# Every fourth expert value row moved from the TensorE sum in PSUM to a VectorE sum in SBUF

## The edit

The experts 3, 7, 11, ... of each token block are weighted and added by VectorE into `v_sum` in SBUF, and TensorE and ScalarE's diagonals leave them out. The add of expert n stands on VectorE just ahead of the dot of expert n + 1 and waits for its weight. The gather into such a slot waits for VectorE's add. At the end of a phase VectorE adds the two sums.

```diff
+SHARE = 4
...
+    v_sum = [arena[:, 4096:5120], arena[:, 5120:6144]]
...
+    v_added = sem("v_added")
...
+    def by_vector(n):
+
+        return n % SHARE == SHARE - 1
+
+    def by_vector_before(n):
+
+        return n // SHARE
+
+    def by_tensor_before(n):
+
+        return n - n // SHARE
...
             if n >= PAIRS:
-                pool.wait_ge(v_used, n - PAIRS + 1)
+                before = n - PAIRS + 1
+                if by_vector(n - PAIRS):
+                    pool.wait_ge(v_added, by_vector_before(before))
+                else:
+                    pool.wait_ge(v_used, by_tensor_before(before))
...
                 n = phase * NSLOT + i
-                pe.wait_ge(diag_ready, n + 1)
+                if by_vector(n):
+                    continue
+                pe.wait_ge(diag_ready, by_tensor_before(n + 1))
                 for f in range(2):
                     ins = pe.matmul(psF[:, b, f * HALF:(f + 1) * HALF], p_diag[:, n % PAIRS, :],
                                     row_v(n % PAIRS)[:, f * HALF:(f + 1) * HALF],
-                                    start=(i == 0), stop=(i == NSLOT - 1), skip_group_check=True)
+                                    start=(i == 0), stop=(i == NSLOT - 2), skip_group_check=True)
                 ins.then_inc(v_used, 1)
...
                 for s in range(GROUP):
+                    if by_vector(n + s):
+                        continue
                     act.activation(p_diag[:, c + s, :], ident[:], ACT.Copy, scale=p_w[:, c + s:c + s + 1])\
                         .then_inc(diag_ready, 1)
...
-        def norm_sums(b, gate):
+        def norm_sums(b, gate, y):
 
-            link(dve.tensor_tensor(h[:, b, :], psF[:, b, :], gate, ALU.mult))
+            link(dve.tensor_tensor(h[:, b, :], y, gate, ALU.mult))
...
                 c = n % PAIRS
+                if i % SHARE == 0 and n:
+                    add_row(*divmod(n - 1, NSLOT))
                 dve.wait_ge(pair_loaded[c], 16 * (n // PAIRS + 1))
                 dve.scalar_tensor_tensor(row_u(c), row_u(c), 1.0, h[:, b, :], ALU.mult, ALU.mult,
                                          accum_out=p_dots[:, c:c + 1]).then_inc(dot_done, 1)
 
+        def add_row(phase, i):
+
+            n = phase * NSLOT + i
+            c, acc = n % PAIRS, v_sum[phase % TB]
+            dve.wait_ge(w_ready, n + 1)
+            if i == SHARE - 1:
+                ins = dve.tensor_scalar(acc, row_v(c), p_w[:, c:c + 1], None, ALU.mult)
+            else:
+                dve.wait_ge(v_added, by_vector_before(n))
+                ins = dve.scalar_tensor_tensor(acc, row_v(c), p_w[:, c:c + 1], acc, ALU.mult, ALU.add)
+            ins.then_inc(v_added, 1)
+
+        def expert_sums(phase, gate):
+
+            b = phase % TB
+            if phase == 3:
+                add_row(phase, NSLOT - 1)
+            dve.wait_ge(v_added, by_vector_before((phase + 1) * NSLOT))
+            dve.wait_ge(v_used, by_tensor_before((phase + 1) * NSLOT))
+            link(dve.tensor_tensor(h[:, b, :], psF[:, b, :], v_sum[phase % TB], ALU.add))
+            norm_sums(b, gate, h[:, b, :])
...
-            dve.wait_ge(v_used, (b + 1) * NSLOT)
-            norm_sums(b, M_at[:, 0, :])
+            expert_sums(b, M_at[:, 0, :])
...
-            dve.wait_ge(v_used, 3 * NSLOT)
-            norm_sums(0, M_p1[:, 2, :])
+            expert_sums(2, M_p1[:, 2, :])
...
-            dve.wait_ge(v_used, 4 * NSLOT)
-            norm_sums(1, M_p1[:, 2, :])
+            expert_sums(3, M_p1[:, 2, :])
             normalise(1, 5).then_inc(x_done, 1)
```

More of the change, by code:

```diff
@@ L1969, in finish @@
             output_done(dve, st, b)
-            norm_sums(b, M[:, par, 2, :])
+            norm_sums(b, M[:, par, 2, :], psF[:, b, :])
             normalise(b, 0).then_inc(x_ready, 1)
-        def norm_sums(b, gate):
-            link(dve.tensor_tensor(h[:, b, :], psF[:, b, :], gate, ALU.mult))
+        def norm_sums(b, gate, y):
+            link(dve.tensor_tensor(h[:, b, :], y, gate, ALU.mult))
             link(dve.scalar_tensor_tensor(x[:, b, :], x[:, b, :], ALPHA, h[:, b, :], ALU.mult, ALU.add))
@@ L2406, in attend @@
             dve.wait_ge(o_used, 4 * (b + 1))
-            norm_sums(b, M_at[:, 2, :])
+            norm_sums(b, M_at[:, 2, :], psF[:, b, :])
             yield from pause(clock, 32)
```

## The program it belongs to

```python
def peer_ffn(h, w_q, sub_keys, u, v):
    ...
    def chunk(xc):
        q = (xc @ w_q).reshape(PEER_CHUNK, PEER_HEADS, 2, PEER_HALF)
        s = jnp.einsum('thpd,pnd->thpn', q, sub_keys).astype(jnp.float32)
        sv, si = lax.top_k(s, PEER_TOPK)
        ...
        top_s, pos = lax.top_k(cand_s, PEER_TOPK)
        idx = jnp.take_along_axis(cand_i, pos, axis=-1)
        g = jax.nn.softmax(top_s, axis=-1).astype(xc.dtype)
        act = jax.nn.gelu(jnp.einsum('td,thkd->thk', xc, u[idx]), approximate=False)
        return jnp.einsum('thk,thkd->td', g * act, v[idx])
```

## Where the time went without the edit

| what | value |
|---|---|
| time, median of 3 runs | 2898.77 us (2894.86 to 2899.74) |
| the profiled execution's own time | 2900.03 us |
| its span in the trace | 2898.3 us |
| PE busy | 2571.7 us (89%) |
| DVE busy | 1577.7 us (54%) |
| ACT busy | 627.9 us (22%) |
| POOL busy | 683.7 us (24%) |
| DMA in slices 22 to 39 of 40 | busy share 0.9 or more, 398 to 422 GB/s |

### Its profile

How to read it: one execution, slowest core, us unless ns; L and a number is a source line. 1 busy time by engine, 2 the same in 40 slices (tenths; PEclk the granted TensorE clock), 3 DMA queues, 4 the chain that set the end, 5 groups by cost and what they waited for, 6 DMA issues and landing times.

```text
span 2898.3 us, 26617 instructions
## 1 busy us (share of the span) xinstructions
PE 2571.7 (89%) x9807; PEld 1600.3 (55%) x9807; DVE 1577.7 (54%) x3459; ACT 627.9 (22%) x1824; POOL 683.7 (24%) x687
## 2 busy tenths in 40 slices
PE   7999989998999799999899877899878999777776
PEld 5874558855884568748665322554525646232222
DVE  3563135524451536642558895455696565974444
ACT  1001211001000210000133333252333433332222
POOL 1110000100010001100124454233354243543332
PEclk9999999999999999999999999999999999999999
DMA  9994427945893539856589999999999999999997
GB/s 352 352 358 162 176 79 261 347 178 196 290 359 109 189 113 336 321 194 244 208 344 421 421 421 421 413 405 421 421 421 402 421 421 420 421 398 422 421 421 314
DMA packets 255240, 941.45 MB, mean 325 GB/s; under 512 B 19805, under 2 KB 120437, under 8 KB 174214
## 3 DMA queue, kind: packets, MB, share of 16 engines
q0 software_dynamic: 100768, 669.09, 57.0%
q1 hardware_dynamic: 154342, 270.67, 26.2%
HBM read 938.65 MB, written 1.05 MB: 324 GB/s over the span
## 4 chain that ended last, share of the span: by engine, by line
PE 64%; DMA 21%; DVE 9%; ACT 3%; issue 1%; SPq 1%; POOL 1%; DVEq 0%; POOLq 0%
PE psW L921 19%; DMA ring<-in_peer_uv_dram,lamt 19%; PE psF L1222 12%; PE psF L860 11%; PE psW L1302 4%; DVE ring L2324 3%; PE psW L830 2%; PE psW L810 2%; PE psW L1241 2%; PE psW L799 2%; PE psW L841 2%; DMA mring<-in_tail_w_dram 1%; PE psF L896 1%; PE psF L1138 1%; POOL ring L644 1%
## 5 line engine op out<-in xcount | busy, mean ns | idle before, releaser
L1222 PE MATMUL psF<-ring,p_diag 128*128 128x512 f32 x2048 | 957.8, 613 | 222.1 <-ACT p_diag L1604 221.5
L2324 DVE SCALAR_TENSOR_TENSOR ring<-ring,h 128x1024 f32<-128x1024 f32 x512 | 620.6, 1224 | 436.9 <-DMA ring<-in_peer_uv_dram,lamt 434.0
L644 POOL DMA_INDIRECT ring<-in_peer_uv_dram,lamt x512 | 581.6, 1136 | 1035.3 <-PE psF L1222 823.1
L1222 PEld LDWEIGHTS psF<-ring,p_diag 128*128 128x128 f32 x2048 | 379.9, 194 | 745.5 <-issue 391.9
L921 PE MATMUL psW<-hT,ring 128*128 128x256 f32 x2560 | 558.4, 380 | 4.0 <-DMA ring<-in_ffn_w_gu_dram 4.0
L921 PEld LDWEIGHTS psW<-hT,ring 128*128 128x128 f32 x2560 | 487.2, 190 | 79.6 <-issue 10.0
L860 PE MATMUL psF<-ring,arena 128*128 128x512 f32 x704 | 304.2, 593 | 3.2 <-DVE arena L2007 3.0
L860 PEld LDWEIGHTS psF<-ring,arena 128*128 128x128 f32 x704 | 133.4, 190 | 171.7 <-issue 166.5
L1597 ACT ACTIVATE small<-small 128x2 f32<-128x2 f32 x256 | 51.9, 203 | 698.7 <-DVE ring L2324 698.6
L1604 ACT ACTIVATE p_diag<-ident,small 128x128 f32<-128x128 f32 x512 | 177.6, 394 | 8.4
L1489 ACT ACTIVATE arena<-psW 128x256 f32<-128x256 f32 x88 | 33.7, 383 | 609.9 <-PE psW L921 545.9
(11 more groups left out here) (314 smaller groups left out, 2249.5 us busy)
## 6 DMA issues: line engine op xcount, KB each, us to landing
ring<-in_ffn_w_gu_dram SPq DMA_DIRECT2D x88, 1024.0 KB, 8.0
mring<-in_tail_w_dram SPq DMA_DIRECT2D x56, 1024.0 KB
mring<-in_mod_t_dram POOLq DMA_DIRECT2D x43, 1024.0 KB, 7.2
ring<-in_ffn_w_down_dram SPq DMA_DIRECT2D x20, 2048.0 KB, 9.5
ring<-in_conv_w_in_dram SPq DMA_DIRECT2D x12, 2048.0 KB, 7.9
mring<-in_ada_w_dram POOLq DMA_DIRECT2D x22, 1024.0 KB, 7.8
M<-in_mod_t_dram POOLq DMA_DIRECT2D x21, 1024.0 KB, 7.2
mring<-in_cond_w_dram POOLq DMA_DIRECT2D x17, 1024.0 KB, 8.5
```

Of the source, the lines that this page charges most:

```text
L644: pool.indirect_dma_start(out=pair(n % PAIRS), out_offset=None, in_=rows, in_offset=bass.IndirectOffsetOnAxis(ap=s_idx[:, c:c + 1], axis=0 ...
L1222: ins = pe.matmul(psF[:, b, f * HALF:(f + 1) * HALF], p_diag[:, n % PAIRS, :], row_v(n % PAIRS)[:, f * HALF:(f + 1) * HALF], start=(i == 0 ...
L2324: dve.scalar_tensor_tensor(row_u(c), row_u(c), 1.0, h[:, b, :], ALU.mult, ALU.mult, accum_out=p_dots[:, c:c + 1]).then_inc(dot_done, 1)
```

## Expected

The prediction took the gathers, with DMA engines full at 422 GB/s, to bound the kernel where the change acts. From 2898.8 us it added 9 for VectorE's lag and subtracted 4 and 0.5: about 2903 us, range 2893 to 2916.

## Measured

Run time went up by 0.52%.

The changed kernel takes 2913.15 us (median of 4 runs, 2910.83 to 2918.45), the kernel before 2896.93 us in the runs beside it. The ratio on record is 1.0052, with a 95% interval of 1.0041 to 1.0064: slower by about 15 us. (The ratios here are estimates and can differ by up to 0.001 from the quotient of two medians; the medians above differ by 16.2 us.) The runs of each kernel spread over 5 to 8 us. The profiled execution took 2910.83 us with a span of 2909.1 us.

A forecast was written before the change was run, and what follows sets the result against it.

The forecast's parts named there:

- The gathers bound the kernel there, and the 314 us taken from TensorE are no gain: Where the change acts: gathers fill the DMA engines at 422 GB/s, so removing 512 matmuls, about 314 us busy, saves nothing itself.
- In plain stretches the add and its wait fit: Stretches without expert choices: four rows take 9.9 us, VectorE needs 4.9 for dots and 1.2 for the add; nothing changes.
- VectorE falls behind where experts are chosen, and the ends of phases 1 and 2 have nothing in hand: Three expert-choice stretches: VectorE lags about 3, 5 and 2 us; slots already used up ending phases 1 and 2; 9 lost.
- The eight slots hide part of the lag: Expert-choice stretches: the eight gather slots absorb part of VectorE's lag, leaving 9 us lost in all.
- TensorE's relief at the start gives 4 us back: At 1480 to 1520 us TensorE is full, gathers some 4.5 us short; a quarter less row work returns about 4 us.
- The end comes 0.5 us earlier: At the kernel's end, one row's matmuls are swapped for an add and a sum: about 0.5 us less.

## Afterwards

### Why the prediction was right or wrong

The prediction was 2903 us, slower by 4 us, in a range of 2893 to 2916; measured were 2913.15 us, slower by about 15 us (ratio 1.0052). The direction and the mechanism were right, the size was not: that the range holds the result is owed to its width. The main cause is VectorE's time for the adds in the stretches in which it also chooses experts: there it has next to nothing left, falls behind the gathers, frees the slots late, and the DMA engines, which bound this part of the kernel, lose 17.4 us more there than before. (Lost DMA time is the length of a stage times the share by which its rate stays below the full 421.5 GB/s.) With the adds cut to 8 of 1024 columns and their waits and TensorE's smaller share as in the change, the kernel took 2897.44 us (ratio 1.0003), and 2.8 of the 17.4 us were left. With 60 of the 128 adds left, all at the choices, it took 2910.75 us (1.005); with the other 68 alone 2901.04 us (1.0006, no measurable loss).

- **The gathers bound the kernel there, and the 314 us taken from TensorE are no gain.** Right that they are no gain, wrong in the number: TensorE's busy time in these rows fell by 117.8 us (957.8 to 840.0), as the matmuls left took longer. Before and after, a plain stretch of 200 us gathers at 422 GB/s, with TensorE at 148 and at 130 us.
- **In plain stretches the add and its wait fit.** Right. VectorE waited 0.8 us for the weight of a row and then took 1.28 us for the add. The stage from the 416th gather to the last took 235.9 us before and 235.5 us after.
- **VectorE falls behind where experts are chosen, and the ends of phases 1 and 2 have nothing in hand.** Right in kind. This was the term that was mis-sized: 9 us counted, 17.4 us found, and it is the step that failed. The DMA time lost rose by 7.2 us in the choices of phase 0 (0.3 to 7.5), by 5.7 us at the end of phase 1 (3.7 to 9.4) and by 4.5 us at the end of phase 2 (4.0 to 8.5), where 3, 5 and 2 us were forecast (10 in sum, of which 9 were counted, as the slots were to hide part; 26 us of adds less 22.4 us of waits is 3.6 and not 3).
- **Why it came out too small.** All 22.4 us for which VectorE waited for gathers in 1540 to 1750 us were set against the adds as spare time. But the choices begin earlier, at about 1483 us: from 1480 to 1520 us VectorE is now busy for 36.5 of 40 us (27.4 before), so it comes into the counted stretch without a reserve. Nor could the waits be used up: 2.6 us of them stayed, 1.8 us for weights were new, and the add takes 1283 ns and not the 1224 ns of the dot from which it was priced. From 1640 to 1720 us VectorE is busy for 78.0 of 80 us. GpSimd's gather issues took 0.1 us longer each in that stage as well (113.63 to 123.27 us in all), an effect of the fuller VectorE that was not in the sum. This account is read from the two traces; no run separates its parts.
- **The eight slots hide part of the lag.** Too generous. The lower clock that TensorE is granted when it has fewer rows takes some of that reserve: in a pair of the plain stretch the gathers into its two slots are issued 3.3 and 5.7 us after the pair's matmuls start, before it was 2.3 and 4.0 us. The prediction did not think of the clock at all (mean granted 0.976 before, 0.933 after). By itself it costs nothing that can be measured: the kernel with 8-column adds ran at 0.939 and took 2897.44 us. Nor is it needed for the loss: with TensorE doing all rows too, at 0.970, the kernel took 2920.68 us. How much it adds to the loss when VectorE is late as well stays open. In the choices of phase 0 that kernel lost 5.1 us and the change 7.5 us, but that kernel also holds a quarter of the slots until both engines have used them.
- **TensorE's relief at the start gives 4 us back.** About right: the DMA time lost until the 32nd gather is issued fell from 30.3 to 26.9 us, 3.4 us. With the 8-column adds it fell by 1.4 us only, so part of that may be chance.
- **The end comes 0.5 us earlier.** Not seen, and it doesn't matter: from the start of the last dot to the first multiplication of the closing normalisation it took 6.2 us before and 6.0 us after, with the joined sum in between, but from the issue of the last gather to the end it took 30.6 us before and 30.9 us after.

On the clock, the Trainium skill (TensorE: Matmul & The Clock Gate, The HAM clock gate) says that the gate knows two levels, 1.2 and 2.4 GHz, and that activity sets which one is granted. By that rule, a TensorE with fewer rows would run part of its matmuls at half speed. The trace agrees: from 2640 to 2840 us the granted clock fell from 1.00 to 0.90, the median matmul of a value row stayed at 592 ns, and the longest went from 697 to 1222 ns.

### What to carry to other kernels

Work taken off one engine and given to another is to be priced in the stretch where the receiver is fullest, and the time for which that engine waits for data is an upper bound of its spare time, not the spare time: here 26 us of adds against 22.4 us of waits lost 7.2 us and not 3.6. Where transfers bound the kernel, count DMA time lost per stage, cut at the same piece of work in both kernels; here it held 12.9 of the 13.8 us and named the stages. It says where time is lost; the cause took the runs that narrowed or moved the adds. And if a share of work has to be moved, move it where the receiver is idle: 68 adds outside the choices cost nothing measurable, 60 at them cost nearly all.

### What the runs showed of the hardware

- VectorE's scalar_tensor_tensor over 128 x 1024 fp32 takes 1283 ns when its scalar is read per partition from SBUF (L2361), and 1222 to 1224 ns when the scalar is a constant (L2349, L2324). The kernel's 128 x 512 form with a per-partition scalar takes 751 to 752 ns, and 691 ns with a constant (L1916, which reads one tensor from PSUM). So such a scalar costs about 60 ns for each instruction at both widths. The Trainium skill (VectorE: DVE Perf Modes, The TRN2 errata) has (N + 151) / 0.96 ns for an fp32 add of two tensors; for 1024 columns an estimate by it is 1224 ns, and the trace agrees for the constant scalar.
- Removing a quarter of TensorE's rows lowered the mean granted clock of the whole span from 0.976 to 0.933. The matmuls of the value rows went from 957.8 to 840.0 us, where three quarters of 957.8 us would be 718.4 us: about half of what was taken off came back in longer matmuls. That cost no measurable time by itself: with 8-column adds, where these matmuls took 826.3 us, the kernel ran at a ratio of 1.0003.
